# Sample-head preparation moved into the state-space units, and four state buffers, in a hybrid decoder step on 8 cores

**Profile.** How to read it: one execution, slowest core, us unless ns; L and a number is a source line. 1 busy time by engine, 2 the same in 40 slices (tenths; PEclk the granted TensorE clock), 3 DMA queues, 4 the chain that set the end, 5 groups by cost and what they waited for, 6 DMA issues and landing times.

```text
span 2767.3 us, 55502 instructions; the slowest of 8 cores (2716.0 to 2767.3 us)
## 1 busy us (share of the span) xinstructions
PE 2526.9 (91%) x18451; PEld 1666.8 (60%) x18451; DVE 1454.6 (53%) x3054; ACT 930.2 (34%) x2421; POOL 393.8 (14%) x338
## 2 busy tenths in 40 slices
PE   5878899999998988898788899999999999999997
PEld 4657677877776766677665545544454445444543
DVE  5776678768666656666655225224422441343135
ACT  5864566756664533534421103000000000000004
POOL 2111211211111011111122000110111011001102
PEclk9999999999999999899788899999999999999999
DMA  9653544545545354636386946854684477457743
GB/s 235 156 90 55 94 84 76 83 87 79 79 83 80 41 56 42 83 44 112 86 247 183 197 121 111 92 64 44 77 92 57 48 80 89 44 60 83 80 43 137
DMA packets 563505, 255.58 MB, mean 92 GB/s; under 512 B 406649, under 2 KB 534549, under 8 KB 559514
## 3 DMA queue, kind: packets, MB, share of 16 engines
q0 software_dynamic: 307152, 105.00, 35.7%
q1 hardware_dynamic: 255934, 145.98, 22.1%
q10 hardware_dynamic: 144, 1.05, 0.1%
HBM read 304.64 MB, written 52.33 MB: 129 GB/s over the span
## 4 chain that ended last, share of the span: by engine, by line
PE 76%; DVE 7%; DMA 7%; issue 4%; ACT 3%; SPq 2%; POOL 1%; DVEq 0%; ACTq 0%; POOLq 0%
PE pb L1834 12%; PE pb L1838 12%; PE pb L1847 12%; PE pb L1407 11%; PE pb L1813 5%; PE pb L1441 4%; PE pb L1352 3%; PE pb L1362 2%; PE pb L1346 2%; SPq L3233 2%; DMA w<-w_in 2%; DMA gbs<-GRd 1%; DVE t L2390 1%; PE pb L1702 1%; PE pb L1566 1%
## 5 line engine op out<-in xcount | busy, mean ns | idle before, releaser
L1407 PE MATMUL pb<-hT,w 128*128 128x348 bf16 (+1 forms) x2976 | 507.7, 320 | 33.6 <-DVE t1k L2390 9.5
L1407 PEld LDWEIGHTS pb<-hT,w 128*128 128x128 bf16 x2976 | 293.7, 100 | 181.2 <-issue 38.3
L2390 DVE TENSOR_TENSOR fft<-sil,pb 128x512 bf16<-128x512 f32 x132 | 73.2, 555 | 607.6 <-PE pb L1838 607.6
L2364 ACT ACTIVATE sil<-pb 128x512 f32<-128x512 f32 x132 | 64.9, 491 | 928.8 <-PE pb L1834 928.8
L1834 PE MATMUL pb<-h2t,wg 128*128 128x512 bf16 (+1 forms) x2112 | 366.0, 326 | 0.0
L1838 PE MATMUL pb<-h2t,wu 128*128 128x512 bf16 (+1 forms) x2112 | 364.7, 326 | 0.0
L1847 PE MATMUL pb<-wd,fft 128*128 128x512 bf16 x1584 | 344.0, 379 | 0.7 <-DVE x L2390 0.7
L2390 DVE TENSOR_TENSOR x<-x,pb 128x512 f32<-128x512 f32 x396 | 269.7, 687 | 70.2 <-PE pb L1847 69.7
L1834 PEld LDWEIGHTS pb<-h2t,wg 128*128 128x128 bf16 x2112 | 179.8, 98 | 169.3 <-issue 1.6
L1838 PEld LDWEIGHTS pb<-h2t,wu 128*128 128x128 bf16 x2112 | 178.9, 98 | 166.2
L1847 PEld LDWEIGHTS pb<-wd,fft 128*128 128x128 bf16 x1584 | 154.5, 98 | 185.3 <-issue 1.6
(11 more groups left out here) (391 smaller groups left out, 3703.6 us busy)
## 6 DMA issues: line engine op xcount, KB each, us to landing
w<-w_in POOLq DMA_DIRECT2D x52, 512.0 KB, 8.0
wg<-w_gate POOLq DMA_DIRECT2D x44, 512.0 KB, 8.4
wu<-w_up POOLq DMA_DIRECT2D x44, 512.0 KB, 11.2
wd<-w_down POOLq DMA_DIRECT2D x11, 2048.0 KB, 21.9
xs<-xin SPq DMA_DIRECT2D x17, 1024.0 KB, 7.6
xs<-xin SPq DMA_DIRECT2D x36, 256.0 KB, 3.1
y<-yb SPq DMA_DIRECT2D x9, 1024.0 KB, 4.5
gbc<-GRd SPq DMA_DIRECT2D x32, 256.0 KB, 4.5
```

The source lines that it names most:

```text
L1407: ins = pe.matmul(b[:, 0:n + 4], W3[:, kc, :], hT3[:, kc, t0:t0 + n + 4], start=(kc == 0), stop=(kc == 15))
L2364: done(act.activation(SIL[c % 2][:, 0:n], PS8.of('gate', fb, ci)[:, 0:n], AF.Silu), 'gate', fb, ci)
L2390: done(dve.tensor_tensor(out, a, b, op), *what)
```

**Starting point.**

| what | before |
|---|---|
| median (lowest to highest) of 3 runs | 2760.6 us (2756.66 to 2938.39) |
| profiled execution | 2768.92 us |
| its span, slowest core (0) | 2767.3 us |
| spans of the 8 cores | 2716.0 to 2767.3 us |
| mean granted TensorE clock of core 0 | 0.951 of full speed |
| TensorE / VectorE / ScalarE / GpSimd busy | 91% / 53% / 34% / 14% |
| read / written in HBM | 304.64 MB / 52.33 MB |

**Computes.**

```python
def hybrid_layer(x, gdn_conv, gdn_S, ssm_conv, ssm_h, p):
    h = rmsnorm(x, p['attn_norm_w'])
    proj = h @ p['w_in'].astype(jnp.float32)
    ...
    qkv, gdn_conv_new = causal_conv(qkv_raw, gdn_conv, p['gdn_conv_w'], None)
    ...
    o, gdn_S_new = gated_delta_chunked(q, k, v, g, beta, gdn_S.astype(jnp.float32))
    ...
    y, ssm_h_new = ssd_chunked(xs, dt, A, Bh, Ch, ssm_h.astype(jnp.float32))
    ...
    x = x + mix @ p['w_out'].astype(jnp.float32)
    h2 = rmsnorm(x, p['ffn_norm_w'])
    ff = jax.nn.silu(h2 @ p['w_gate'].astype(jnp.float32)) * (h2 @ p['w_up'].astype(jnp.float32))
    x = x + ff @ p['w_down'].astype(jnp.float32)

def gated_delta_chunked(q, k, v, g, beta, S0):
    ...
    low = jnp.where(strict, jnp.einsum('nbhid,nbhjd->nbhij', kb, kc) * decay, 0.0)
    amat = low + jnp.eye(c, dtype=low.dtype)
    ...
    sol = lax.linalg.triangular_solve(amat, rhs, left_side=True, lower=True, unit_diagonal=True)
    ...
    def step(S, inp):
        u_i, w_i, qk_i, qd_i, kd_i, gl_i = inp
        v_new = u_i - jnp.einsum('bhcd,bhde->bhce', w_i, S)
        o = jnp.einsum('bhcd,bhde->bhce', qd_i, S) + jnp.einsum('bhij,bhje->bhie', qk_i, v_new)
        S = S * gl_i[..., None, None] + jnp.einsum('bhcd,bhce->bhde', kd_i, v_new)
        return S, o
```

**Patch.** The preparation of the 8 sample heads (keys' norms, decay, Gram matrix, the inverse of the 64 small triangular systems, query-key products) gets its own inputs, `pin`, in two groups of four heads, and its own tiles, and is ranked in unit 9 instead of after unit 13. Its results go through DRAM (`PFd`, and the new `SQd`) and are read back by `sin2`. Both kinds of state tile get a fourth buffer. The rows of gates for `p` = 6 and 7 of unit 13 get tiles of their own (`GBX`), free once the preparation is done. The second transposition of the state-space sample output moves from the plan to behind the first three output tiles. Several durations given to the planner change too.

```diff
-        p.add(A, ('silz', u, k), 1.05, period(u, 1) - 60, [(V, ('zc', u, k, 1))], table='silu')
+        p.add(A, ('silz', u, k), 1.05, period(u, 1) - 60, [(V, ('zc', u, k, 1)), (V, ('zc', u, k, 0))], table='silu')
...
-        if pp >= 6:
+        if pp >= 6 and u == 13:
+            w.append((S, ('spo',), 3.5))
+        elif pp >= 6:
             w.append((L, ('me', u, 2 * (pp - 2) + 1)))
...
-def plan_sample_gdn(p):
-    r = period(13, 1) + 30
-    p.add(S, ('sin',), 3.0, r, DEND + [(S, ('spill', 7), 2.0)])
...
-        if h >= 3:
-            w.append(('dma', ('sts', h - 3), 1.0))
-        p.add(S, ('stl', h), 0.9, r, w)
-        p.add('dma', ('stl', h), 7.0, r, [(S, ('stl', h), 2.0)])
+def plan_sample_prep(p):
+    r = period(9, 0)
     for g in (0, 1):
...
+        w = [(S, ('gend',)), (S, ('spill', 7), 2.0)]
+        if g:
+            w += [(S, ('snto', 0), 3.5), (S, ('sqo', 0), 3.5)]
+        p.add(S, ('pin', g), 1.5, r, w)
+        p.add(P, ('pkt', g), 0.45, r, [(S, ('pin', g), 4.0), (A, ('gend',))], 'R', (A, ('pktq', g)))
+        p.add(A, ('pktq', g), 2.0, r, [(P, ('pkt', g))])
+        p.add(A, ('slnk', g), 0.6, r, [(A, ('pktq', g))], table='exp')
+        p.add(V, ('slnk', g), 0.6, r, [(A, ('slnk', g)), (V, ('gend',))])
+        p.add(A, ('skd', g), 0.25, r, [(V, ('slnk', g))], table='exp')
+        p.add(V, ('sdte', g), 1.15, r, [(V, ('slnk', g)), (S, ('pin', g), 4.0)])
+        p.add(A, ('sdt', g), 0.62, r, [(V, ('sdte', g))], table='exp')
+        p.add(P, ('sgram', g), 0.9, r, [(S, ('pin', g), 4.0), (V, ('sdte', g))], 'R', (V, ('snt', g)))
         p.add(V, ('snt', g), 0.7, r, [(P, ('sgram', g)), (A, ('sdt', g))])
-    p.add(S, ('snto',), 0.6, r, [(V, ('snt', 0)), (V, ('snt', 1))])
-    p.add(S, ('sub',), 0.6, r, [(S, ('snto',), 3.5), (P, ('y', 12, 15))])
+        p.add(S, ('snto', g), 0.4, r, [(V, ('snt', g))])
+        p.add(P, ('sqk', g), 0.9, r, [(P, ('sgram', g))], 'R', (V, ('sqk', g)))
+        p.add(V, ('sqk', g), 0.7, r, [(P, ('sqk', g)), (V, ('snt', g))])
+        p.add(S, ('sqo', g), 0.4, r, [(V, ('sqk', g))])
+    p.add(S, ('sub',), 0.6, r, [(S, ('snto', 1), 3.5), (S, ('snto', 0), 3.5), (V, ('sqk', 1))])
     p.add(V, ('sbase4',), 1.9, r, [(S, ('sub',), 3.5)])
...
     p.add(S, ('spo',), 0.6, r, [(V, ('sbase16', 3))])
-    p.add(S, ('spb',), 0.4, r, [(S, ('spo',), 3.5)])
+
+
+def plan_sample_gdn(p):
+    r = period(13, 1) + 30
+    p.add(S, ('sin',), 1.6, r, DEND + [(S, ('sqo', 1), 3.5)])
+    p.add(S, ('sin2',), 1.6, r, [(S, ('stl', 0)), (S, ('spo',), 3.5)])
+    for h in range(8):
+        w = [(S, ('sin2',) if h == 1 else ('stl', h - 1))] if h else [(S, ('sin',))]
+        if h >= 4:
+            w.append(('dma', ('sts', h - 4), 1.0))
+        p.add(S, ('stl', h), 2.5, r, w)
+        p.add('dma', ('stl', h), 5.0, r, [(S, ('stl', h), 1.0)])
...
     for b in range(8):
         w = [(S, ('hnl', b - 1))] if b else DEND
         if b == 1:
+            w.append((L, ('me', 13, 15)))
+        elif b == 2:
             w.append((S, ('ssl',)))
-        elif b == 2:
+        elif b == 3:
             w += [(P, ('sxt', 1)), (P, ('alp',))]
-        elif b >= 3:
-            w.append(('dma', ('hns', b - 3), 1.0))
+        elif b >= 4:
+            w.append(('dma', ('hns', b - 4), 1.0))
...
         for ot, dq in OUTS:
+            if (ot, dq) == (3, 0):
+                pe.wait_ge(*C.at('symc', 1))
+                b = bank(PS8, 'sym', 1)
+                for i in range(4):
+                    ins = pe.transpose(tl(b, i), tl(SMX, i), ID)
+                put(ins, 'sym', 1)
...
         dve.wait_ge(*C.at('ps', 'shu', 7, 3))
-        dve.wait_ge(*C.at('ps', 'sym', 1))
-        dve.wait_ge(*C.at('smix_s', 1))
...
         def gbs(u, p):
-            if p >= 6:
+            extra = u == 13 and p >= 6
+            if extra:
+                sp.wait_ge(*C.at('p_out', 's'))
+            elif p >= 6:
...
         def sin():
...
-            dma(SKQ4[:, 0], SCVd[8:16].rearrange("b p t -> p b t"), 'skq', 'skq0')
-            dma(SKQ4[:, 1], SCVd[0:8].rearrange("b p t -> p b t"), 'skq', 'skq')
+            dma(SKQ4[:, 1], SCVd[0:8].rearrange("b p t -> p b t"), 'skq', 'skq0')
             dma(v3(SGB, 8), bass.AP(GRSd.tensor, 0, [[0, 128], [128, 8], [1, 128]]), 'sgb', 'sgb')
+            dma(SKQ4[:, 0], SCVd[8:16].rearrange("b p t -> p b t"), 'skq', 'skq')
+
+        def sin2():
+            sp.wait_ge(*C.at('p_out', 's'))
+            sp.wait_ge(*C.at('sq_out', 1))
             dma(v3(SV, 8), SCVd[16:24].rearrange("b p t -> p b t"), 'sv_in', 'sv_in')
+            dma(v3(SPB, 8), rows_of(PFd, 16, 8), 'spb', 'spb')
+            dma(v3(SQM, 8), SQd.rearrange("b p t -> p b t"), 'sqm_in', 'sqm_in')
             dma(SZG, ZSd[:, 0:1024], 'szg', 'szg')
...
         for i in range(3, 36):
             sp.wait_ge(*C.at('out', *OUTS[i - 3]))
             load_x2(i)
+            if i == 5:
+                symo(1)
+            elif i == 6:
+                sp.wait_ge(*C.at('smix_s', 1))
+                dma(MIXT3[:, 8:16, 1024:1152], MIXd[8:16, :, 1024:1152].rearrange("k p t -> p k t"), 'mixt_s', 'mixt_s')
```

More of the change, by code:

```diff
@@ L770, in plan_sample_gdn @@
     p.add(S, ('spo',), 0.6, r, [(V, ('sbase16', 3))])
-    p.add(S, ('spb',), 0.4, r, [(S, ('spo',), 3.5)])
-    for g in (0, 1):
-        p.add(P, ('svt', g), 0.45, r, [(S, ('sin',), 8.0), (A, ('slnk',))], 'R', (A, ('svt', g)))
+def plan_sample_gdn(p):
[8 more added lines that the diff above has]
+        p.add('dma', ('stl', h), 5.0, r, [(S, ('stl', h), 1.0)])
+    for g in (0, 1):
+        p.add(P, ('sqt', g), 0.45, r, [(S, ('sin',), 5.0), (A, ('gend',))], 'R', (A, ('sqtq', g)))
+        p.add(A, ('sqtq', g), 2.0, r, [(P, ('sqt', g))])
+        p.add(A, ('segb', g), 0.62, r, [(S, ('sin',), 5.0)], table='exp')
+        p.add(V, ('sqd', g), 0.7, r, [(P, ('sqt', g)), (A, ('segb', g))])
+        p.add(P, ('skt', g), 0.45, r, [(S, ('sin',), 5.0)], 'R', (A, ('skt', g)))
+        p.add(A, ('skt', g), 0.6, r, [(P, ('skt', g))])
+        p.add(P, ('svt', g), 0.45, r, [(S, ('sin2',), 8.0), (A, ('slnk', 1))], 'R', (A, ('svt', g)))
         p.add(A, ('svt', g), 1.5, r, [(P, ('svt', g))])
[L775 to L778, removed]
     p.add(A, ('slnq',), 0.6, r, [(A, ('sqtq', 0)), (A, ('sqtq', 1))], table='exp')
@@ L819, in plan_sample_gdn @@
             p.add(S, ('smix', g), 2.0, r, [(A, ('str', g))])
-    w = [(V, ('sf5', 1))] + [('dma', ('sts', h), 1.0) for h in (5, 6, 7)]
+    w = [(V, ('sf5', 1))] + [('dma', ('sts', h), 1.0) for h in (4, 5, 6, 7)]
     for q in range(4):
@@ L892, in plan_sample_ssm @@
         p.add(A, ('syr', g), 1.2, r + 1, [(A, ('sysq', g))], table='exp')
-        p.add(P, ('sym', g), 0.45, r + 1, [(A, ('syr', g))] + ([(S, ('symo', 0), 2.0)] if g else []), 'R', (V, ('sym', g)))
-        p.add(V, ('sym', g), 0.7, r + 1, [(P, ('sym', g))])
-        p.add(S, ('symo', g), 2.0, r + 1, [(V, ('sym', g))])
+        if g == 0:
+            p.add(P, ('sym', g), 0.45, r + 1, [(A, ('syr', g))], 'R', (V, ('sym', g)))
+            p.add(V, ('sym', g), 0.7, r + 1, [(P, ('sym', g))])
+            p.add(S, ('symo', g), 2.0, r + 1, [(V, ('sym', g))])
 w_before = {(u, tg, b): (u - (tg == 0), (tg - 1) % 4, b) if u + tg and b < 64 else None
@@ L913, in make_order @@
         (plan_gdn if UNITS[u][0] == 'g' else plan_ssm)(p, u)
+    plan_sample_prep(p)
     plan_sample_gdn(p)
@@ L1213, in build, with gates_of @@
     HO = M.take("ho", 256)
+    pk_at = M.at
+    PKK, PQQ, PDT, PNT = (M.take(n, 512) for n in ("pkk", "pqq", "pdt", "pnt"))
+    M = Region(pk_at, 8192)
+    SUB, SRR = M.take("sub", 256), M.take("srr", 256)
+    M.at = pk_at + 4096
+    SRT, STB = M.take("srt", 256), M.take("stb", 256)
+    GBX = [Region(pk_at + 4096 * i, 4096).take("gbx%d" % i, 1024) for i in range(2)]
+    def gates_of(u, p):
+        return GBX[p - 6] if u == 13 and p >= 6 else GBS[p % 2]
     M = Region(HT_AT, 16 * 2048 * 2)
@@ L1220, in build @@
     SKT = M.take("skt", 1024)
-    SNT = M.take("snt", 1024)
     SPB = M.take("spb", 1024)
@@ L1224, in build @@
     SGB = M.take("sgb", 1024)
-    SDT = M.take("sdt", 1024)
-    ST = [M.take("st%d" % i, 2048) for i in range(3)]
+    ST = [M.take("st%d" % i, 2048) for i in range(4)]
     SZG = M.take("szg", 1024)
@@ L1234, in build @@
     SMS = M.take("sms", 512, BF16)
-    SUB, SRR, SRT, STB = (M.take(n, 256) for n in ("sub", "srr", "srt", "stb"))
     M = Region(HT_AT + 16 * 2048 * 2, 16 * HW_ * 2 - 16 * 2048 * 2)
@@ L1262, in build @@
     SAE = M.take("sae", 1024)
-    HN += [M.take("hn1", 2048), Region(hn2_at, 8192).take("hn2", 2048)]
+    HN += [Region(pk_at, 8192).take("hn1", 2048), M.take("hn2", 2048), Region(hn2_at, 8192).take("hn3", 2048)]
     HTS += [M.take("hts1", 512)]
@@ L1642, in skt, with pkt @@
             tr4(('skt', g), [SKQ4[:, 0, 4 * g + i, :] for i in range(4)])
+        def pkt(g):
+            pe.wait_ge(*C.at('p_in', g))
+            tr4(('pkt', g), [tl(PKK, i) for i in range(4)])
         def sgram(g):
-            pe.wait_ge(*C.at('skq'))
```

(108 more changed lines are left out.)

65 lines of the change are left out of this document (19 added, 46 removed).

**After the run.** The kernel now needs 1.5% less time.

| what | before | after |
|---|---|---|
| median (lowest to highest) | 2849.49 us of 4 (2756.66 to 3020.01) | 2723.95 us of 4 (2705.74 to 3087.17) |
| ratio, with its 95% interval | | 0.9848 (0.9804 to 0.9893) |
| spans of the 8 cores | 2716.0 to 2767.3 us | 2685.6 to 2718.7 us |
| clock of the slowest core, of full speed | 0.951 | 0.958 |

Two runs of before and one of after were disturbed on one die and count in the medians, not in the ratio. The ratio makes 2760.6 us into 2718.6 us: 42 us less, with an interval of 30 to 54 us.

A forecast was written before the change was run, and what follows sets the result against it. Between about 1295 and 1575 us a chain of transfers and small steps, not TensorE, was taken as the limit, holding back the output projection. Terms: 9 + 12 + 8 - 4 = 25 us off, predicting 2735 us, range 2710 to 2766 us.

The forecast's parts named there:

- the likeliest case: Whole kernel: a change in time of within 2%, given a chance of 0.85; faster by over 2% had 0.11, slower 0.04.
- the third term: State loads and idle part near 1530 us: a fourth buffer and the late transposition take away much of both, 8 us.
- Small stores behind big loads: Head of sample stage: fewer, smaller loads ahead of small stores in SyncE's queue give back 9 of TensorE's 16.5 us wait.
- The preparation: Sample heads' inverse, 1350 to 1360 us: done during state-space units, first state update starts 10 to 17 us earlier; 12 counted.
- Costs: Moved matmuls in units where TensorE is nearly full, and full transfers near 1530 us: 4 us taken off.
- The rival of the forecast: All engines replanned; prepared steps delay state-space units more than the sample stage gains, about 2775 us; no chance of its own.

**Why the prediction was right or wrong.**

The kernel became 1.52% faster, 42 us (30 to 54 by the interval). The forecast was 2735 us, 25.6 us less than before; the median of 2723.95 us lies in its range and the likeliest case, within 2%, came true, but the saving was 1.6 times the forecast. Below, the sample stage is the part of the kernel from the first load of sample inputs to the output projection, mean of the 8 cores: it fell from 276.3 to 235.3 us, by 41.0, where the three gains of the forecast make 29.

**The main cause of the outcome** is the moved preparation of the sample heads, the largest part that was measured. With it, and the split of the sample loads that goes with it, but without the fourth buffers, the late transposition and the early gate rows, the stage fell to 255.3 us, by 21.0 us, and the kernel by 0.65%, 18 us (interval 0.32 to 0.98%). The way of it can be read in the trace: the first update of a state tile comes 44.8 us into the stage instead of 83.5, and as tiles are given back sooner, the stream of loads and stores, in which no transfer ran from 1350 to 1360 us before, with all buffers full, goes on sooner. The other 20.0 us came when the three remaining edits were added to it.

**The step that failed** is the third term, the fourth buffers and the late transposition: 8 us were forecast, and on top of the preparation the remaining edits gave 20.0. With each step of the forecast:

- **Fourth buffers and late transposition, forecast 8 us: too small, and priced by a wait that did not go.** The term was read from TensorE's wait for state-space tiles, 7.2 us on one core. That wait is 9.9 us in the mean of the cores before and 11.9 us after. The gain lies elsewhere: with three buffers of each kind in the changed kernel the last gated-delta update came 18.6 us later and the stage was 8.9 us longer, and the kernel's gain was 21 us instead of 42 (ratios 0.9924 and 0.9848, whose intervals meet); with the transposition back in its place the stage was 4.2 us longer.
- **Small stores behind big loads, forecast 9 us: wrong in its mechanism, near in its number.** The idea was that fewer and smaller loads ahead of a small store, of the last convolution rows of a state-space unit, free ScalarE, and so TensorE, sooner. But as much stands ahead of it as before: 5.5 MB, since one state tile of 1 MB less is made up by two loads of 512 KB of prepared results. From the first load to its issue the store took 16.1 us before (1294.77 to 1310.82 us), and after it takes 16.7 (1284.03 to 1300.69 us). The queue of core 6 after, up to the store, and ScalarE behind it:

```profile
1284.03 0.36 SPq L3283 DMA_DIRECT2D skq<-SCVd  x1
1284.44 1.24 SPq L3283 DMA_DIRECT2D sgb<-GRSd  x1
1285.72 0.43 SPq L3283 DMA_DIRECT2D skq<-SCVd  x1
1286.37 1.46 SPq L3283 DMA_DIRECT2D st<-st_g  x1
1287.99 6.33 SPq L3283 DMA_DIRECT2D sv<-SCVd  x1
1294.36 1.61 SPq L3283 DMA_DIRECT2D spb<-PFd  x1
1296.01 1.63 SPq L3283 DMA_DIRECT2D sqm<-SQd  x1
1297.69 1.93 SPq L3283 DMA_DIRECT2D szg<-ZSd  x1
1299.84 0.74 SPq L3283 DMA_DIRECT2D st<-st_g  x1
1300.69 5.24 SPq L3283 DMA_DIRECT2D sconv_s<-cstb  x1
```

```profile
1309.64 0.26 ACT L1988 COPY cstb<-pb 51x128 f32<-51x128 f32 x1 [7.27 <-DMA sconv_p<-cstb]
```

  ScalarE passes the store 23.6 us into the stage before and 25.6 after; only its wait is shorter, 7.27 instead of 15.71 us, since it has other steps to do ahead of it. TensorE too finds work in that time, much of it the reading of the first state tile, so that its idle time in the first 60 us of the stage fell from 22.1 to 13.0 us, and to 12.5 with the preparation moved and none of the three other edits. These 9.1 us are what was forecast, but they did not come from an earlier store; that the numbers meet is luck. With the store put first in the kernel before, nothing was gained: the stage took 281.0 us, and TensorE's longest wait at its head, 16.2 us in the mean, became one of 13.3 us (16.4 at most) behind the last rows of gates, which stand in the same queue.
- **The preparation, forecast 12 us: right in its mechanism, its steps mis-sized both ways.** The first state update was to come 10 to 17 us earlier, the length of the inverse's chain. In its stage it came 38.7 us earlier with the preparation moved, with which the norms, the decay, the Gram matrices and their transpositions left the same queues too; with only the wait for the inverse taken out of the kernel before (the updates then use the inverses of a prompt head) it came 14.1 us earlier. Of the 38.7 us only 20.8 were left at the last update. The 21.0 us of the stage hold this term and the one above, and equal 9 + 12. As the lead of the first update was three times what was counted, and about half of it was lost again by the last, this too is in part luck.
- **Costs, forecast 4 us: not contradicted.** The stage starts 3.0 us later in the mean, with cores that differ by up to 43.5 us.
- **The early rows of gates of the last state-space unit, not priced: no gain seen.** With them undone the stage was 1.1 us shorter.

The parts measured one by one make 21.0 + 8.9 + 4.2 = 34.1 of the 41.0 us. The other 6.9 were not found in any part. The kernel without the fourth buffers, but with all else, has a stage 11.1 us shorter than with the preparation alone, of which the transposition explains 4.2 to 6.1; the rest may lie in the order in which the planner laid the steps, or in the parts acting together, but that was only argued, not shown.

The rival of the forecast, that late small transfers and prepared steps delay the units before, did not come: the preparation ran from 950 to 1090 us, and the stage behind those units starts at 1275.4 us instead of 1272.4.

**What to carry to other kernels.**

Where a stream of tiles is loaded, updated and stored through a few buffers, look for the first update, not for the longest wait: all that stands between the loads and that update and needs none of the tiles can be done earlier, and it is priced by the whole of it, not by its last chain. A lead gained there is not kept whole: of 38.7 us at the first update, 20.8 were left at the last, with three buffers of each kind. Price a buffer by when its stream ends, not by the wait of one engine for one tile: the last update of a kind came 18.6 us later with a buffer less, while the wait from which the buffer had been priced was no shorter with it, 11.9 us with four of each kind and 11.4 with three. Where the plan of all engines is made anew with each edit, compare marks within the stage on all cores, since the mark ahead of it moved by up to 24.5 us with no step there changed.

**What the runs showed of the hardware that had not been expected.**

The issue of a transfer can take as long as much of the transfer. In SyncE's queue on core 6 after the change, two loads of a state tile of 1 MB, alike but for their head:

```profile
1420.96 0.70 SPq L3283 DMA_DIRECT2D hn<-st_s  x1
...
1446.40 10.71 SPq L3283 DMA_DIRECT2D hn<-st_s  x1
1457.36 19.17 SPq L3283 DMA_DIRECT2D sst_s<-hn  x3
1476.74 11.33 SPq L3283 DMA_DIRECT2D hn<-st_s  x2
```

The first was issued in 0.70 us and landed 8.7 us after its start, the second took 10.71 us of 17.9 to landing. The transfer engines were nearly full both times, with a share of 0.91 from 1420 to 1421.7 us and of 0.93 from 1446 to 1457 us, so that full engines alone do not make an issue long. Rows with x2 or x3 merge several issues and what the queue waited between them: of the three stores the issues took 3.35, 3.15 and 11.22 us, and the load for which TensorE then waits 14.2 us stands right behind them: it is issued from 1476.74 us on. The stretch from 1480 us has a DMA share of 1.02 and no work on any engine.

The Trainium skill (DMA: Bandwidth & Descriptors, Issuing engines are not separate DMA queues) says that the time that an engine needs to start a DMA is usually small beside the DMA itself. The load with 0.70 of 8.7 us agrees, the one with 10.71 of 17.9 us does not; the measurement decides. What makes an issue long, no run here tells.

TensorE's granted clock was 0.50, the lower of its two levels of 1.2 and 2.4 GHz, from 1310 to 1320 us both when it did nothing in the kernel before and when it worked for 7.10 us of the ten after the change. In the ten before these it had worked for 4.91 us at 0.98 before the change, and for 7.24 us at 0.79 after. So a filled gap did not at once run at full speed; over the whole stage the clock rose from 0.80 to 0.83.
